# First phase of a hybrid block in five k ranges instead of four, and another place for TensorE's own modulation sums

### What is the reference?

```python
mod = silu(c) @ ada_w + ada_b                     # ada_w: 2048 x 12288
sh1, sc1, g1, sh2, sc2, g2 = split(mod, 6)
u = rms_norm(x, mix_norm_pre) * (1.0 + sc1) + sh1
proj = u @ w_in                                   # w_in: 2048 x 16384
rq, rk, rv, rg, mq, mk, mv, ga, gb = split(proj)
...                                               # retention, block attention, gates, output projection
x = x + (1.0 + g1) * rms_norm(y, mix_norm_post)
u = rms_norm(x, ffn_norm_pre) * (1.0 + sc2) + sh2
x = x + (1.0 + g2) * rms_norm(conv_ffn(u), ffn_norm_post)
```

### What does the change do?

The first two pairs become ranges of their own, with 4 MB of modulation and seven half-length weight groups each; the other three ranges keep two pairs. TensorE's own slot (DIRECT) is number 1 in the opening range, and its sums stand between the last four transposes of x; the second and the last range have none, so VectorE takes all 16 steps there, and sum_first begins the accumulation; the third and fourth range keep slot 6. The idle products ahead of the first range go from 16 and 14 to 8 and 8.

```diff
-FIRST_PAIRS = ((0, 1), (2, 3), (4, 5), (6, 7))
+FIRST_PAIRS = ((0,), (1,), (2, 3), (4, 5), (6, 7))
 STAGES = len(FIRST_PAIRS)
 FIRST_ORDER = ((0, 1, RV0, 2, 3, RQ0, RK0),) * (STAGES - 1) + ((RV0, 0, 1, RQ0, 2, 3, RK0),)
 SUM_BEHIND = (RQ0,) * (STAGES - 1) + (None,)
+DIRECT = (1, None, 6, 6, None)
...
         def ada_steps(st):
 
-            return KT - ada_rows(st)
+            return KT if DIRECT[st] is None else KT - ada_rows(st)
 
         def direct_slot(st):
 
-            return ada_slots(st) - 2
+            return ada_slots(st) if DIRECT[st] is None else DIRECT[st]
...
                     if slot_ == direct_slot(st_):
-                        sp.wait_ge(ada1_direct, st_ + 1)
+                        sp.wait_ge(ada1_direct, sum(d is not None for d in DIRECT[:st_ + 1]))
...
                     turn(pair % 4, [x_sb[:, t, (2 * pair + k) * P:(2 * pair + k + 1) * P]
                                     for k in range(2) for t in range(T)]).then_inc(x_turned, 1)
+                    if pair >= 4:
+                        direct_sums(0, 4 * (pair - 4), 4 * (pair - 3))
...
                     last = pe.matmul(ps[:, 7, i:i + 1], ada_acc1[:, st % 2, i * P:(i + 1) * P], ones[:, 0:1],
-                                     start=False, stop=i == width - 1)
+                                     start=DIRECT[st] is None and i == 0, stop=i == width - 1)
                 last.then_inc(ada1_summed, 1)
...
-                        if g == SUM_BEHIND[st] and (i, k) != (0, 0):
-                            direct_sums(st + 1, (None, 0, 4, 10)[2 * i + k], (None, 4, 10, 16)[2 * i + k])
+                        if g == RQ0 and st < STAGES - 1 and DIRECT[st + 1] is not None:
+                            if len(FIRST_PAIRS[st]) == 1:
+                                direct_sums(st + 1, 8 * k, 8 * k + 8)
+                            elif (i, k) != (0, 0):
+                                direct_sums(st + 1, (None, 0, 4, 10)[2 * i + k], (None, 4, 10, 16)[2 * i + k])
...
+            pe.wait_ge(cols_ready, 2)
             turn_x()
...
             last.then_inc(cols_turned, 1)
-            keep_warm(16)
-            direct_sums(0, 0, 16)
+            keep_warm(8)
             sum_first(0)
-            keep_warm(14)
+            keep_warm(8)
```

### What does the profiler show before the change?

The page is one execution under the profiler, slowest core; times in us unless marked ns, Lnnn a source line. Parts: engine busy times, 40 slices in busy tenths (PEclk is TensorE's granted clock), DMA queues, the critical chain, the costliest instruction groups (busy, mean ns, idle before and its releaser), DMA issues.

```text
span 1876.3 us, 25391 instructions
## 1 busy us (share of the span) xinstructions
PE 1824.4 (97%) x8980; PEld 1544.9 (82%) x8980; DVE 1321.3 (70%) x1896; ACT 870.2 (46%) x1005; POOL 100.5 (5%) x141
## 2 busy tenths in 40 slices
PE   5999999999999999999989988999999999999998
PEld 5888788887888888888778877888888888888886
DVE  4888777877676767687787666776677777754455
ACT  4534544344454545463434546444444444444444
POOL 0000011111111111111110000000000000000000
PEclk8999999999999999999999998999999999999999
DMA  9998677777878787877775653556565555555552
GB/s 352 387 362 315 192 253 252 257 251 253 268 243 277 243 264 249 277 241 266 265 272 196 227 176 122 193 185 196 179 196 184 191 189 184 197 187 194 198 184 110
DMA packets 247793, 432.67 MB, mean 231 GB/s; under 512 B 10308, under 2 KB 101108, under 8 KB 247088
## 3 DMA queue, kind: packets, MB, share of 16 engines
q1 hardware_dynamic: 227936, 360.77, 58.6%
q0 software_dynamic: 18688, 67.33, 9.6%
q10 hardware_dynamic: 1104, 3.70, 0.5%
HBM read 429.66 MB, written 2.10 MB: 230 GB/s over the span
## 4 chain that ended last, share of the span: by engine, by line
PE 75%; DMA 11%; DVE 10%; issue 2%; ACT 1%; SPq 0%; POOLq 0%; DVEq 0%; ACTq 0%
PE ps L866 17%; DMA ada_ring<-in_ada_w 10%; PE ps L540 10%; PE ps L542 9%; PE ps L541 9%; PE ps L874 9%; PE ps L933 4%; PE ps L932 4%; PE ps L931 4%; DVE w_low L1341 4%; DVE ada_acc L1367 3%; PE ps L562 1%; PE ps L656 1%; PE ps L658 1%; PE ps L657 1%
## 5 line engine op out<-in xcount | busy, mean ns | idle before, releaser
L1341 DVE TENSOR_TENSOR w_low<-stage,w_high 128x1024 fp32r<-128x1024 f32 x608 | 743.0, 1223 | 316.0 <-ACT w_high L977 299.7
L977 ACT ACTIVATE w_high<-stage 128x1024 fp32r<-128x1024 f32 x552 | 583.9, 1060 | 786.1 <-PE ps L542 415.5
L540 PE MATMUL ps<-w_high,lhs 128*128 128x512 f32 x1280 | 506.4, 396 | 3.6 <-DVE w_low L1341 3.6
L542 PE MATMUL ps<-w_high,lhs 128*128 128x512 f32 x1280 | 499.5, 390 | 0.0
L541 PE MATMUL ps<-w_low,lhs 128*128 128x512 f32 x1280 | 499.0, 390 | 0.0
L866 PE MATMUL ps<-lhs,w_high 128*128 128x512 f32 x1408 | 338.4, 392 | 2.2 <-issue 2.2
L1367 DVE SCALAR_TENSOR_TENSOR ada_acc<-ada_ring,c_act,ada_acc 128x256 f32<-128x256 f32 x480 | 231.3, 482 | 117.6 <-DMA ada_ring<-in_ada_w 114.1
L866 PEld LDWEIGHTS ps<-lhs,w_high 128*128 128x128 f32 x1408 | 259.6, 189 | 52.8 <-issue 2.5
L540 PEld LDWEIGHTS ps<-w_high,lhs 128*128 128x128 f32 x1280 | 240.9, 188 | 54.0 <-issue 5.1
L542 PEld LDWEIGHTS ps<-w_high,lhs 128*128 128x128 f32 x1280 | 240.7, 188 | 51.2
L541 PEld LDWEIGHTS ps<-w_low,lhs 128*128 128x128 f32 x1280 | 240.9, 188 | 48.4
(11 more groups left out here) (194 smaller groups left out, 1181.7 us busy)
## 6 DMA issues: line engine op xcount, KB each, us to landing
stage<-in_w_in SPq DMA_DIRECT2D x100, 1024.0 KB, 6.3
stage<-in_ffn_w_up SPq DMA_DIRECT2D x176, 512.0 KB, 4.4
ada_ring<-in_ada_w POOLq DMA_DIRECT2D x128, 512.0 KB, 6.7
stage<-in_ffn_w_down SPq DMA_DIRECT2D x44, 1024.0 KB, 5.0
ada_first<-in_ada_w SPq DMA_DIRECT2D x64, 512.0 KB, 8.0
stage<-in_w_in SPq DMA_DIRECT2D x56, 512.0 KB, 8.5
stage<-in_ret_w_o SPq DMA_DIRECT2D x16, 1024.0 KB, 5.8
stage<-in_moba_w_o SPq DMA_DIRECT2D x16, 1024.0 KB, 5.2
```

The costliest lines, as they stand in the source:

```text
L540: pe.matmul(acc, hi, w_high[:, slot, k, :], start=kt == 0, stop=False)
L542: last = pe.matmul(acc, lo, w_high[:, slot, k, :], start=False, stop=kt == KT - 1)
L977: act.activation(w_high[:, h % 4, :, :], stage[:, slot, 2 * (h % 2):2 * (h % 2) + 2, :], ACT.Copy).then_inc(high_ready, 1)
L1341: dve.tensor_tensor(w_low[:, h % 4, :, :], stage[:, slot, 2 * (h % 2):2 * (h % 2) + 2, :], w_high[:, h % 4, :, :].bitcast(F32), ALU.subtra ...
```

### How long did it take before?

| | |
|---|---|
| time, median of 3 runs | 1880.57 us (1877.95 to 1882.24) |
| profiled execution: time, span | 1878.11 us, 1876.3 us |
| TensorE (PE) busy | 1824.4 us, 97% |
| VectorE (DVE) busy | 1321.3 us, 70% |
| ScalarE (ACT) busy | 870.2 us, 46% |
| DMA, mean over the span | 231 GB/s; 352, 387, 362 and 315 in the first four of 40 slices |
| granted TensorE clock, of full speed | 0.8 in the first slice, 0.9 or more in all others |

### What happened to the run time?

Run time went up by 0.61%.

The changed kernel takes 1890.7 us (median of 15 runs, 1882.8 to 1898.9), the kernel before 1878.6 us beside it (15 runs, 1871.5 to 1883.5). The ratio is 1.0061, 95% interval 1.0047 to 1.0075: slower, by 11 to 12 us. The profiled executions have spans of 1885.9 and 1876.3 us, so the traces hold 9.6 us of it.

What follows compares the result with a forecast made beforehand. TensorE, busy 97%, bounds the kernel and passes on shifts of the first phase's end, where VectorE sets the pace. Last sum +3 us, less about 1 us for shorter waits, gives +2.4: 1883 us, range 1873 to 1890.

Steps and rivals of the forecast that it cites:

- the engine that gives back the early start: VectorE in the first phase: eight more additions (4.9 us), two more full-width steps' worth (2.5), shorter-step overhead, a boundary (2 to 4).
- First product at 31 us instead of 46.9: Opening range: 4 MB of modulation instead of 8 saves 11 us at 387 GB/s, and own-product sums leave the path.
- The second range's sum at 50 us: Range one, after the first product: 9 splits and 16 half steps of about 0.65 us, sum at about 50 us.
- an overhead of shorter steps: VectorE's shorter modulation steps: some overhead added to its work, no size given.
- The third range's sum at 86 us: Range two: seven splits, 14 full steps, eight additions, about 31 us, 35 with waits; sum about 86, formerly 83.4.
- The two last intervals: Between the last sums: 45 us, then 47.5 with two steps more; last sum about 178.5 instead of 175.3.
- The prediction's terms for VectorE in such an interval: Per two-pair range: 14 splits, 14 steps, 8 additions, left operand, about 41 us, plus some 4 us of boundary waits.
- Shorter waits behind the sums, worth 1 us: Behind sums that have no own products: shorter waits take about 1 us off the +3 us.
- The strongest way to the other side: VectorE's added work falls into its idle time, TensorE keeps 10 of its 16 us: 1871 us; faster overall 0.27.

### Why was the prediction wrong?

The prediction named VectorE as the engine that gives back the early start, and that held. What failed is a size. It put the stretch from the first product to the sum of the second range's modulation at 19 us (31 to 50 us), and named no wait of VectorE in it; in the trace it took 22.4 (32.6 to 55.1). It forecast +2.4 us (1883), and the ratio of 1.0061 is +11 to 12 us, outside its range of 1873 to 1890. A range's sum is here the sum over partitions, on TensorE, that ends a range's modulation and from which the range's left operand follows.

**The main cause.** The range split off at the front makes VectorE work 9.2 us more ahead of the sum for the third range: busy 62.7 us up to it, where the kernel before was busy 53.4 us up to the sum that stands in the same place. VectorE's idle time is the same 15 us in both, and the sum comes 9.0 us later. With four ranges instead of five and the rest of the opening as changed, the ratio to the kernel before was 1.0001 (0.9984 to 1.0017), so the loss comes with the fifth range; with five ranges and TensorE's own sums put back into every range it was still 1.0042 (1.0026 to 1.0058). With the eight new additions into the gate cut to 16 columns and the second range's steps to half their columns, it fell from 1.0061 to 1.0017 (0.9997 to 1.0038); with the additions alone cut, to 1.0038 (1.0022 to 1.0053). So work of VectorE is the larger part of it (0.44 of 0.61% by the two ratios). The opposite test is weaker: about as much work put on VectorE in the kernel before, by doing eight splits twice, moved the same sum by 6.1 us and the ratio to 1.0019 (1.0002 to 1.0037) only. The rest goes with what else the new range brings, one more boundary with its waits and TensorE's lower clock behind them, and neither was tried alone.

**First product at 31 us instead of 46.9: nearly right.** It came at 32.6, and at 34.9 and 32.5 in two other executions whose code is the same up to there. The early start is real, but TensorE spent it: it waited 8.8 us for VectorE between 50 and 96 us and 2.3 us behind a late weight load, and some 30 products at the lower clock cost about 6 us (an estimate, 30 times 0.2).

**The second range's sum at 50 us: it came at 55.1.** This is the step that failed first. The price was nine splits of 1.23 us and 16 half-width steps of 0.65; one split and one step stand ahead of the first product, which leaves 19.6 us. The first product was 1.6 us late. Behind it VectorE was busy 20.0 us up to the sum and idle 2.4, of which 1.6 were a wait for ScalarE's rounding. The work was nearly right because two errors met: the next instruction starts 0.72 us after a half-width step and not 0.65 (1.1 us for 15 of them), and 1.14 us after a split and not 1.23 (0.7 us for eight). The execution with the additions alone cut runs the same code up to here; it was idle for 0.7 us and reached this sum at 53.1. So 3 to 5 us of the miss arise here, two of them by the execution.

The two traces give the half-width step: 1.28 us at 1024 columns and 0.75 at 512, so 0.53 us for each 512 columns and 0.22 that don't shrink with the width. The 0.48 us at 256 columns, of the run with the steps halved, fits. The prediction named an overhead of shorter steps without a figure; on 26 such steps it is 2.8 us (19.5 us, where half of 1.28 each would be 16.7), 11 of them ahead of the first product.

The Trainium skill, page "VectorE: DVE Perf Modes", section "The TRN2 errata — SBUF-src ops pay a fixed extra latency per instruction", says that operations that read SBUF pay a fixed cost per instruction, and gives (N+151)/0.96 ns for a float32 tensor_tensor add of N columns. The trace agrees for tensor_tensor: the page's formula gives 691 ns at 512 columns and 1224 at 1024, the left operand's difference took 692 and the weight split 1222. The accumulation step, another operation, lies about 60 ns above it at both widths.

**The third range's sum at 86 us: it came at 92.4.** The interval was put at 36 us and took 37.3. So 5 of the 6.4 us were already lost at the second sum. TensorE's own part of this boundary ran longer than reckoned as well: after a wait of 4.1 us for a gate addition its products were 0.43 us apart instead of 0.23, and the sum took 2.5 us instead of 1.8. VectorE had ended its last step at 90.7 us, 1.6 us ahead of the sum.

**The two last intervals: 45 and 47.5 us forecast, 45.4 and 45.9 measured.** There TensorE has no sums of its own to do for the last range and waits 3.4 us for VectorE. That the two more steps of the last range cost less than they were put at isn't shown: with four ranges instead of five, code that is the same as in the kernel before took 48.1 and 48.2 us where that one took 45.4 and 46.6. The prediction's terms for VectorE in such an interval add up to 42 us, not 41, and leave 4 us of waits; the kernel before was busy 39.0 us of its 45.4 and idle 6.4. With both own sums given back to TensorE, the four sums stayed within 0.7 us of their places, but the first product was 2.9 us later and the ratio's interval overlaps the changed kernel's; whether moving sums between the two engines is neutral stays open.

**Shorter waits behind the sums, worth 1 us: no gain seen.** VectorE's wait behind the last sum did fall, from 3.7 to 2.1 us, but the first rotation behind the phase came 10.1 us late where the last sum was 8.4 us late. TensorE's granted clock was 0.83 from 180 to 190 us, after its wait, where it was 1.00 before.

**The strongest way to the other side** was that VectorE's idle time would take up the work, for 1871 us. In the changed kernel it took up none of it, the 15 us of idle time stayed. It took up a part where work was added without a new boundary: with 9.8 us of repeated splits in the kernel before, the sum came 6.1 us later.

**What was not the main cause.** With the first weight loads put ahead of the slots that held them back, TensorE's wait of 2.3 us went, its wait for VectorE's steps grew from 1.6 to 3.7 us, the third range's sum came at 93.5 us, and the ratio stayed at 1.0059 (1.0036 to 1.0082). The first product was 2.9 us later in that run, so a small share of the loads isn't ruled out.

What stays open: some 0.17% is left when VectorE's work is cut, inside that run's uncertainty; how much of the loss the lower clock and the new boundary make wasn't tried alone. Nor was another order of VectorE's list, with the gate additions ahead of the steps, though TensorE's two longest waits in the second range's products (3.1 and 4.1 us) are for additions that stand behind steps. The traces hold 9.6 us of the 12 us between the medians; within them the miss adds up to 5.1 us at the second range's sum, 1.3 at the third's, 1.2 back in the last two intervals and 2.0 behind the last sum.

### What carries over to other kernels?

A smaller first piece starts the pipeline early, but every piece also costs fixed work (here eight additions of 0.68 us, and 0.22 us in each half-width step that doesn't shrink with it) and one more boundary. Price that on the engine that paces the phase, not on the one that starts it, with its waits, and price a halved operation from two widths in the trace, never as half. A start gained ahead of a paced phase was worth nothing here, where the pacing engine's work up to the next fixed point didn't shrink and its idle time stayed.

Before you credit an edit with a shift in a trace, look for a shift ahead of the first instruction that it touches. With the additions alone cut, 2.0 of the 4.4 us were there before the first addition; in the run with both cuts of VectorE's work, the first product was 2.3 us later though nothing ahead of it was changed.

### What did the runs show of the hardware?

Behind waits of 2.3 to 4.1 us ahead of the third range's sum TensorE was on its lower clock for some products each time: after the wait of 2.3 us eight products or so followed at 0.43 us, after the one of 3.1 us six, after the one of 4.1 us thirteen. A wait isn't the only thing that it followed: in the kernel before the granted clock was 0.83 from 130 to 140 us, with products 0.43 us apart from 131.8 to 134.8, behind 28 products of one column that ran from 127.3 to 130.5, and with no wait of more than 0.4 us from 47 us to there. From 50 to 130 us that kernel runs at 1.00; the changed kernel's granted clock is 0.83, 0.83, 0.98, 0.68 and 0.66 in the five windows from 50 to 100 us.

The opening's modulation in rows half as long came slower: 358 GB/s from 20 to 30 us, where the kernel before moved 387. Whether the length of the rows makes it wasn't tried.
